# Wider attention items between the feed-forward matmuls of a fused encoder block

## What was changed

Attention items are no longer a fixed list but are drawn from an `Attention` object, which is told how many key tiles the next item may have. An item that `paced` puts directly behind an Fu unit (and not within four units of a down unit) may have BURST = 3; all others have 2. A rest of four tiles is cut into 2 and 2. In an item all scores come first (two banks for each tile, so six for three tiles), then the value products of the item ahead, then the exponentials as units of their own ("ex"), which is where the score banks go back into the queue. PT stays at 8 half-tiles, now used as a ring of 4 pairs. PV covers two or three tiles, waits for the exponentials of the first head of the pair, multiplies, then waits for those of the second head, and signals after every tile that it has read. The pacing model's costs of QK and PV are restated.

```diff
+BURST = 3
+NPAIR = 4
...
-def paced(main, side, limit, lo):
+def paced(main, a, limit, lo):
 
     out = []
     pe = act = dve = 0.0
-    todo = deque(side)
     gap = 9.0
+    down = False
     for p, unit in enumerate(main):
         c = cost(unit)
         pe += c[0]
@@ -84,51 +86,90 @@
         act = max(act, pe) + c[1] if c[1] else act
         dve = max(dve, act if unit[0] == "Fg" else pe) + c[2] if c[2] else dve
         out.append(unit)
-        if p < lo or not todo or max(act, dve) - pe > limit or gap < 1.7:
+        down = unit[0] == "D" or (down and unit[0] not in ("GA", "GB", "BA", "BB"))
+        if p < lo or a.over or max(act, dve) - pe > limit or gap < 1.7:
             continue
-        for u in todo.popleft():
+        wide = not down and unit[0] == "Fu" and p + 4 < len(main) and all(u[0] != "D" for u in main[p:p + 4])
+        for u in a.next(BURST if wide else 2):
             c = cost(u)
             pe += c[0]
             act = max(act, pe) + c[1] if c[1] else act
             dve = max(dve, pe) + c[2] if c[2] else dve
             out.append(u)
         gap = 0.0
-    return out, len(todo)
-
-
-def pace(main, side, lo=0):
-
-    for k in range(200):
-        out, left = paced(main, side, 0.05 * k - 2.0, lo)
-        if not left:
+    return out, a.over
+
+
+def pace(main, i, NT, lo=0):
+
+    for k in range(400):
+        out, over = paced(main, Attention(i, NT), 0.05 * k - 2.0, lo)
+        if over:
             return out
-    raise ValueError("no room for %d items" % left)
-
-
-def attention_items(i, NT):
-    t = i % NT
-    kts = list(range(0, 4 * t + 4, 2))
-    steps = [(hp, kt) for hp in range(4) for kt in kts]
-    items = []
-    turns = []
-    for n, (hp, kt) in enumerate(steps):
-        item = [("QK", i, hp, kt, 4 * (n % 2)), ("QK", i, hp, kt + 1, 4 * (n % 2) + 2)]
-        turn = turns.pop(0)[1] if turns and turns[0][0] <= n else None
-        if n:
-            hq, kq = steps[n - 1]
-            item.append(("PV", i, hq, kq, 4 * ((n - 1) % 2)))
-            if kq == kts[-1]:
-                item.append(("fin", i, hq))
-                turns.append((n + TURN, hq))
+    raise ValueError("no room for the items of %d" % i)
+
+
+class Attention:
+
+
+    def __init__(self, i, NT):
+        self.i = i
+        t = i % NT
+        self.diag = 4 * t
+        self.kts = list(range(4 * t + 4))
+        self.hp = 0
+        self.at = 0
+        self.pairs = 0
+        self.before = None
+        self.turns = []
+        self.step = 0
+        self.over = False
+
+    def next(self, size):
+
+        i, hp = self.i, self.hp
+        item = []
+        kts = ()
+        if hp < 4:
+            left = len(self.kts) - self.at
+            n = 2 if left == 4 else min(size, left)
+            kts = tuple(self.kts[self.at:self.at + n])
+            item += [("QK", i, hp, kt) for kt in kts]
+        turn = self.turns.pop(0)[1] if self.turns and self.turns[0][0] <= self.step else None
+        if hp == 4 and turn is None and self.before is None:
+            self.over = True
+            return item
+        late = []
+        if self.before:
+            hq, kq, sls = self.before
+            item.append(("PV", i, hq, kq, sls))
+            if kq[-1] == self.kts[-1]:
+                late.append(("fin", i, hq))
+                self.turns.append((self.step + TURN, hq))
+            self.before = None
+        if kts:
+            sls = tuple(2 * ((self.pairs + j) % NPAIR) for j in range(len(kts)))
+            self.pairs += len(kts)
+            item += [("ex", i, hp, kt, sl) for kt, sl in zip(kts, sls)]
+            self.before = (hp, kts, sls)
+            self.at += len(kts)
+            if self.at == len(self.kts):
+                self.at = 0
+                self.hp += 1
+        item += late
         if turn is not None:
             item.append(("yT", i, turn))
-        if kt >= 4 * t:
-            item += [("mk", i, hp, kt), ("mk", i, hp, kt + 1)]
-        items.append(item)
-    hq, kq = steps[-1]
-    items.append([("yT", i, h) for n, h in turns] +
-                 [("PV", i, hq, kq, 4 * ((len(steps) - 1) % 2)), ("fin", i, hq)])
-    items.append([("yT", i, hq)])
+        item += [("mk", i, hp, kt) for kt in kts if kt >= self.diag]
+        self.step += 1
+        self.over = self.hp == 4 and not self.before and not self.turns
+        return item
+
+
+def attention_items(i, NT):
+    a = Attention(i, NT)
+    items = []
+    while not a.over:
+        items.append(a.next(2))
     return items
...
-        if len(qk) == 2:
+        if len(qk) > 1:
...
-            m = pace(ahead + m[:lim], attention_items(i, NT), 1) + m[lim:]
+            m = pace(ahead + m[:lim], i, NT, 1) + m[lim:]
...
-    pt_free = [[] for _ in range(8)]
+    pt_free = [[] for _ in range(2 * NPAIR)]
...
         elif k == "QK":
-            i, hp, kt, sl = a
             u.b2, u.free2 = N.bank.popleft()
             take(u)
             u.pe = tick("pe")
-            u.pt = pt_free[sl] + pt_free[sl + 1]
+            T["QK", a] = u
+        elif k == "ex":
+            i, hp, kt, sl = a
+            q = T["QK", a[:3]]
+            u.banks, u.pe = [q.b2, q.b], q.pe
+            u.pt = [list(pt_free[sl]), list(pt_free[sl + 1])]
             if hp == 0 and kt < 4:
-                u.pt = u.pt + [T["Q", i, 3], T["ebl", i, 3]]
+                u.pt[0] += [T["Q", i, 3], T["ebl", i, 3]]
             u.e = [tick("a_exp"), tick("a_exp")]
-            give(u.b2, u.e[0])
-            give(u.b, u.e[1])
-            ready = [u.e[1]]
+            give(u.banks[0], u.e[0])
+            give(u.banks[1], u.e[1])
             T["PT", i, hp, kt] = (sl, u.e)
-            T["PT", sl] = ready
+            T["PT", sl] = [[u.e[0]], [u.e[1]]]
             T["explast", i] = u.e[1]
         elif k == "mk":
             i, hp, kt = a
             u.sl, u.e = T["PT", i, hp, kt]
             u.mask = [tick("v_mask"), tick("v_mask")]
-            T["PT", u.sl] = T["PT", u.sl] + [u.mask[1]]
+            T["PT", u.sl] = [[u.mask[0]], [u.mask[1]]]
         elif k == "PV":
-            i, hp, kt, sl = a
-            if kt == 0:
+            i, hp, kts, sls = a
+            if kts[0] == 0:
                 pv[0] = N.bank.popleft()
                 pv[1] = N.bank.popleft()
                 u.free = pv[0][1] + pv[1][1]
             else:
                 u.free = []
             u.banks = [pv[0][0], pv[1][0]]
-            u.pe = tick("pe")
-            u.ready = T["PT", sl] + T["PT", sl + 2]
-            for x in range(4):
-                pt_free[sl + x] = [u.pe]
+            u.ready = [[v for sl in sls for v in T["PT", sl][x]] for x in range(2)]
+            u.read = [[tick("pe") for sl in sls] for x in range(2)]
+            u.pe = u.read[1][-1]
+            for x in range(2):
+                for sl, v in zip(sls, u.read[x]):
+                    pt_free[sl + x] = [v]
             T["PVlast", i] = u.pe
             T["PV", i, hp] = u.pe
...
-    PT = sb("PT", [128, 8, 512], BF16)
+    PT = sb("PT", [128, 2 * NPAIR, 512], BF16)
...
             elif k == "QK":
-                i, hp, kt, sl = a
+                i, hp, kt = a
                 t = i % NT
                 q0 = max(kt - 4 * t, 0) * 128
                 pe.wait_ge(T["BQ", i, hp], *[T["K", i, h] for h in range(4)])
@@ -1309,18 +1355,17 @@
                                     rhs=QY[64 * x:64 * x + 64, hp, q0:512], start=True, stop=True)
                 last.then_inc(sem(u.pe), 1)
             elif k == "PV":
-                i, hp, kt0, sl = a
+                i, hp, kts, sls = a
                 t = i % NT
                 pe.wait_ge(*u.free)
                 pe.wait_ge(T.get(("one", i, 3)), *[T["V", i, s4] for s4 in range(4)])
-                pe.wait_ge(*u.ready)
                 for x in range(2):
-                    for kk in range(2):
-                        kt = kt0 + kk
+                    pe.wait_ge(*u.ready[x])
+                    for kt, sl, read in zip(kts, sls, u.read[x]):
                         for q in range(max(kt - 4 * t, 0), 4):
-                            last = e.matmul(ps[u.banks[x]][:, q * 65:(q + 1) * 65], lhsT=PT[:, sl + 2 * kk + x, q * 128:(q + 1) * 128],
+                            last = e.matmul(ps[u.banks[x]][:, q * 65:(q + 1) * 65], lhsT=PT[:, sl + x, q * 128:(q + 1) * 128],
                                             rhs=V[:, kt, 2 * hp + x, :], start=kt == 0 and q == 0, stop=kt == 4 * t + 3 and q == 3)
-                last.then_inc(sem(u.pe), 1)
+                        last.then_inc(sem(read), 1)
...
-            elif k == "QK":
+            elif k == "ex":
                 i, hp, kt, sl = a
                 q0 = max(kt - 4 * (i % NT), 0) * 128
                 act.wait_ge(u.pe)
-                act.wait_ge(*u.pt)
                 act.wait_ge(T["nb", i])
-                for x, b in ((0, u.b2), (1, u.b)):
+                for x, b in enumerate(u.banks):
+                    act.wait_ge(*u.pt[x])
```

(6 more changed lines are left out.)

## What the kernel has to compute

```python
def gated_linear_recurrence(q, k, v, logf):
    """S_t = diag(f_t) S_{t-1} + k_t v_t^T, o_t = S_t^T q_t, in chunkwise form."""
...
def forgetting_attention(q, k, v, f_logit, f_bias):
...
    logf = jax.nn.log_sigmoid((f_logit + f_bias).astype(jnp.float32))   # (B, S, H)
    cum = jnp.cumsum(logf, axis=1).transpose(0, 2, 1)                   # (B, H, S)
    scale = B_HEAD_DIM ** -0.5
    outs = []
    for blk in range(seq // Q_BLOCK):
        lo, hi = blk * Q_BLOCK, (blk + 1) * Q_BLOCK
        s = jnp.einsum('bhqd,bhkd->bhqk', qh[:, :, lo:hi], kh[:, :, :hi]).astype(jnp.float32) * scale
        s = s + cum[:, :, lo:hi, None] - cum[:, :, None, :hi]
        causal = (lo + jnp.arange(Q_BLOCK))[:, None] >= jnp.arange(hi)[None, :]
        p = jax.nn.softmax(jnp.where(causal, s, -jnp.inf), axis=-1)
        outs.append(jnp.einsum('bhqk,bhkd->bhqd', p.astype(dt), vh[:, :, :hi]))
...
def reference(x, c, w_ada, b_ada, w_in, fox_f_bias, lb_logits, hgrn_norm_w, w_branch_a, w_branch_b,
              w_out, ln1_w, ln1_b, w_ffn_gate, w_ffn_up, w_ffn_down, ln2_w, ln2_b):
...
        h = x * (1.0 + sc1) + sh1
        proj = h @ w_in[l]                                          # (B, S, N_IN)
        aq, af, ai, ag, bq, bk, bv, bf, gates = jnp.split(proj, splits, axis=-1)
        ya = hgrn2_mixer(aq, af, ai, ag, lower_bounds[l], hgrn_norm_w[l])   # (B, S, A_WIDTH)
        yb = forgetting_attention(bq, bk, bv, bf, fox_f_bias[l])          # (B, S, B_WIDTH)
        gate_a, gate_b = jnp.split(jax.nn.sigmoid(gates), N_BRANCH, axis=-1)
        merged = gate_a * (ya @ w_branch_a[l]) + gate_b * (yb @ w_branch_b[l])
        x = layer_norm(ALPHA * x + (1.0 + g1) * (merged @ w_out[l]), ln1_w[l], ln1_b[l])
        h = x * (1.0 + sc2) + sh2
        ffn = (jax.nn.silu(h @ w_ffn_gate[l]) * (h @ w_ffn_up[l])) @ w_ffn_down[l]
        x = layer_norm(ALPHA * x + (1.0 + g2) * ffn, ln2_w[l], ln2_b[l])
```

## The kernel as it stood

| | |
|---|---|
| median of 3 runs | 4591.28 us (4484.64 to 5167.52) |
| profiled execution, its own time | 4490.62 us |
| its span, slowest core (cores: 4461.8 to 4489.1) | 4489.1 us |
| TensorE busy | 4360.4 us (97%) |
| ScalarE busy | 2467.4 us (55%) |
| VectorE busy | 2224.1 us (50%) |
| GpSimd busy | 857.4 us (19%) |
| granted TensorE clock, mean of the core | 0.993 |
| chain that ended last | PE 87%, DMA 5%, DVE 2%, ACT 2% |

### Its profile

One profiled execution on the slowest core, in us unless ns is written; L12 is line 12 of the kernel. 1 busy time (PEld: TensorE's weight loads), 2 busy tenths in 40 slices (PEclk: granted clock), 3 DMA queues, 4 the chain that ended last, 5 costly groups with the idle time before them and its releaser, 6 DMA issues.

```text
span 4489.1 us, 89228 instructions; the slowest of 8 cores (4461.8 to 4489.1 us)
## 1 busy us (share of the span) xinstructions
PE 4360.4 (97%) x30236; PEld 2079.8 (46%) x30236; DVE 2224.1 (50%) x4024; ACT 2467.4 (55%) x4099; POOL 857.4 (19%) x956
## 2 busy tenths in 40 slices
PE   6799999999999999999999999999999999999998
PEld 3343444445444444444444444454444444444443
DVE  3465655545354453542646465554635436345354
ACT  3445463555657657578424335355464674856841
POOL 1121121303012030130121213030221302103031
PEclk9899999999999999999999999999999999999999
DMA  9999748454363543633646464644636336353354
GB/s 297 295 313 324 242 165 275 135 173 174 123 214 107 167 162 100 202 117 101 217 152 224 141 207 132 218 140 125 223 114 205 125 120 210 109 188 127 103 176 140
DMA packets 212278, 794.71 MB, mean 177 GB/s; under 512 B 24138, under 2 KB 24258, under 8 KB 198532
## 3 DMA queue, kind: packets, MB, share of 16 engines
q1 hardware_dynamic: 202436, 757.21, 51.5%
q0 software_dynamic: 9408, 31.79, 1.8%
HBM read 721.79 MB, written 67.13 MB: 176 GB/s over the span
## 4 chain that ended last, share of the span: by engine, by line
PE 87%; DMA 5%; DVE 2%; ACT 2%; issue 2%; SPq 1%; POOL 0%; DVEq 0%; ACTq 0%; POOLq 0%
PE ps L1289 25%; PE ps L1298 12%; PE ps L1197 9%; PE ps L1139 9%; PE ps L1194 7%; PE ps L1321 6%; PE ps L1308 6%; PE ps L1261 5%; PE ps L1271 5%; ACT PT L1437 1%; DMA V<-wts 1%; PE ps L1279 1%; DMA wts_s<-ring 1%; DMA KT<-wts 1%; DMA bc<-modrow 1%
## 5 line engine op out<-in xcount | busy, mean ns | idle before, releaser
L1437 ACT ACTIVATE PT<-ps,nb 128x512 bf16<-128x512 f32 (+3 forms) x2304 | 1312.3, 654 | 423.5 <-PE ps L1308 422.5
L1289 PE MATMUL ps<-h2T,ring 128*128 128x512 bf16 x5632 | 1285.9, 379 | 15.4 <-DVE TMP L1642 6.7
L1289 PEld LDWEIGHTS ps<-h2T,ring 128*128 128x128 bf16 x5632 | 524.7, 98 | 591.4 <-issue 26.3
L1298 PE MATMUL ps<-ring,G 128*128 128x512 bf16 x2816 | 649.2, 380 | 3.7 <-DMA ring<-wts_s 2.2
L1642 DVE SCALAR_TENSOR_TENSOR TMP<-TMP,ps 128x512 f32<-128x512 f32 x352 | 241.8, 687 | 710.2 <-ACT TMP L1429 710.1
L1197 PE MATMUL ps<-hT,ring 128*128 128x512 bf16 x2032 | 474.1, 382 | 3.8 <-DVE ring L1486 2.0
L1746 POOL TENSOR_SCALAR rstd<-mv 128x1 f32<-128x1 f32 x123 | 58.2, 473 | 2042.7 <-DVE mv L1606 2042.7
L1139 PE MATMUL ps<-hT,ring 128*128 128x512 bf16 x2000 | 444.3, 380 | 0.4 <-DVE ring L1486 0.4
L1298 PEld LDWEIGHTS ps<-ring,G 128*128 128x128 bf16 x2816 | 261.2, 98 | 286.3 <-issue 10.2
L1321 PEld LDWEIGHTS ps<-V,PT 128*128 128x128 bf16 x8448 | 289.6, 98 | 211.4 <-issue 208.4
L1429 ACT ACTIVATE TMP<-ps 128x512 f32<-128x512 f32 x352 | 210.7, 599 | 298.9 <-PE ps L1289 295.7
(11 more groups left out here) (200 smaller groups left out, 4179.9 us busy)
## 6 DMA issues: line engine op xcount, KB each, us to landing
ring<-wts_s SPq DMA_DIRECT2D x943, 512.0 KB, 4.5
KT<-wts SPq DMA_DIRECT2D x40, 1024.0 KB, 17.2
V<-wts SPq DMA_DIRECT2D x40, 1024.0 KB, 18.1
xres<-x SPq DMA_DIRECT2D x64, 512.0 KB, 9.4
y<-xres POOLq DMA_DIRECT2D x60, 512.0 KB, 8.5
G<-xT SPq DMA_DIRECT2D x112, 256.0 KB, 8.5
wts_s<-ring SPq DMA_DIRECT2D x56, 512.0 KB, 14.5
bc<-modrow SPq DMA_DIRECT2D x32, 512.0 KB, 8.3
```

Of the source, the lines that this page charges most:

```text
L1289: last = e.matmul(ps[u.b][:, :], lhsT=w[:, kc, (fc % 2) * 128:(fc % 2 + 1) * 128], rhs=h2T[:, kc, :], start=kc == 0, stop=kc == 7)
L1298: last = e.matmul(ps[u.b][:, :], lhsT=G[:, fc, s4 * 128:(s4 + 1) * 128], rhs=w[:, fc - 4 * g, :], start=fc == 0, stop=fc == 21)
L1437: e.activation(out=PT[:, sl + x, q0:512], in_=ps[b][:, q0:512], func=AF.Exp, bias=nb[:, kt, 2 * hp + x:2 * hp + x + 1]).then_inc(sem(u.e[x ...
```

## Expected

The prediction took TensorE to bound the kernel: 4487 us before, less 28 us for fewer switches, plus 80 us of bank waits, gave 4539 us, about 1.1% slower. It forecast 4538 us, with a range of 4480 to 4590 us.

## On the chip

The edit cost 1.4% of the run time.

| | before | after |
|---|---|---|
| lowest of 6 runs each | 4482.56 us | 4541.85 us |
| all 6 runs | to 5275.94, median 4842.28 us | to 5241.06, median 4744.77 us |
| ratio after / before of undisturbed runs | | 1.0136, 95% interval 1.0112 to 1.0160 |
| span of core 7 in the profiled execution | 4483.7 us | 4540.8 us |

The change makes the kernel 1.4% slower.

The account below looks back on a forecast made before the run.

Parts of the forecast that it names:

- TensorE bounds the kernel, so only its own stream and its waits count: Whole kernel: TensorE, busy 97% of the span at full clock, sets the end; only its stream or waits move it.
- The third tile waits for the banks of Fg and Fu just ahead: Three-tile items: scores could start at 3010.70, but Fu's bank is free only about 3011.15, after VectorE's multiply.
- About 0.45 us in nearly each of some 200 items, 80 us: Ahead of the third tile's scores: TensorE stands still about 0.45 us per item, some 80 us added.
- 28 us saved by fewer switches: Attention items: a three-tile item replaces one and a half, saving 0.14 us each, 28 us in some 200.
- Nothing for the value products that wait by head and the other signals: Value products within attention items: the sum 4487 - 28 + 80 us held no term for their waits by head or signals.
- The range of 4480 to 4590 us: Whole kernel's time: 4480 to 4590 us around 4538 us, with chance 0.84 of staying within 2%.
- the base: Whole kernel before the change: 4487 us, the undisturbed time to which savings and waits were applied.
- The other side: few wide items, or an early multiply, and 4460 us: Items behind Fu: few under full bank pressure, or an earlier multiply; switches and waits by head win 25 us: 4460 us.

## Afterwards

### Why the size came near and the range missed

The main cause of the 1.4% is a wait for a bank of PSUM. Eight banks go round in one queue and the value products hold two; an attention item of three key tiles (a wide item) takes all six others, and the last of them is that of the Fu unit, the feed-forward matmuls just ahead. TensorE stands still until VectorE's multiply has read it: 60.3 us in 119 waits ahead of the third tile's scores and 6.7 us in 23 ahead of value products, on core 7, where the kernel before had none. Three runs show it: with the third tile's scores moved behind the value products the wait fell to 3.9 us and the time from 1.0136 to 1.0050 of before; with items of two tiles and all else as changed there was no such wait and the time was 0.9972; with the wide items behind Fg, whose bank comes free later because a tanh stands ahead of its multiply, there were 74 waits of 1.16 us, and the time was 1.0182 with 78 wide items in place of 149.

Point by point:

- *TensorE bounds the kernel, so only its own stream and its waits count.* Right: the clock did not move, and the 57 us that core 7 took longer are 49 us more of idle time and 8 us more of busy time of TensorE.
- *The third tile waits for the banks of Fg and Fu just ahead.* Right, in the trace instruction by instruction: multiply 3043.16 to 3043.85, scores on at 3044.00. The Trainium skill says, in Perfetto Trace Analysis, Optimization Strategy, that the same gap repeating on the engine that should be saturated can mean too little PSUM for the next tile; the trace agrees, with 119 gaps of 0.51 us on the mean ahead of the same line.
- *About 0.45 us in nearly each of some 200 items, 80 us.* The product came near by luck, as both factors were off in opposite directions. The order list has 149 items of three tiles, not 200: the pacing puts 62 items behind Fg and 222 behind down units, where they keep two tiles, and the two blocks with t = 1 have 0 and 3 of them, the later ones 8 to 18 each. Each pause cost 0.65 us, not 0.45: 0.15 us and not 0.05 us passed from VectorE's end to TensorE's start, and the third tile, alone after a pause, took 0.32 us and not 0.22. 119 x 0.65 = 77 us, and 23 items whose value products waited instead add some 0.32 us each, 7 us.
- *28 us saved by fewer switches.* Over-sized. A wide item without a pause takes 0.76 + 0.74 = 1.50 us, one and a half narrow ones 1.5 x 1.04 = 1.56 us, and each item also costs the dense matmuls ahead of it 0.09 us (1.82 against 1.73 us for eight). That is 0.10 us per wide item, not 0.14, and 16 us in 149.
- *Nothing for the value products that wait by head and the other signals.* Missed: with two tiles at most the rest of the change saved 12 us by the ratio and 8.9 us on core 7, where the idle time ahead of the value products fell by 6.7 us.
- The sum with the measured terms is 77 + 7 - 16 - 9 = 59 us (56 with 12 for the last); core 7 took 4540.8 - 4483.7 = 57 us more. The forecast was 52 us, 1.1%. The mechanism of the loss was right and the sum near, the second in part because the savings by switches were over-sized by about as much as the term put at nothing was worth.
- *The range of 4480 to 4590 us.* The median of the six executions after, 4744.77 us, lies above it, while the lowest, 4541.85 us, is 4 us from the 4538 us forecast. The step that failed is the base: the prediction took 4487 us as the time of before and gave the range the width of the mechanism alone, although the three times then known reached 5167.52 us, with a median of 4591.28 us. What the measurement showed in its place: six executions of the unchanged kernel took 4482.56 to 5275.94 us with a median of 4842.28 us, 355 us over that base, six times what the change costs.
- *The other side: few wide items, or an early multiply, and 4460 us.* The first came true in part (149 for 200), the second did not. With the measured terms and no wait the sum would be 16 + 12 = 28 us under before, some 4460 us as named, but in 119 of 149 items the multiply frees the bank only after the third tile wants it, and in 23 more only after the value products do.

What stays open: with the third tile behind the value products, 29 us for its own switch, 16 and 9 us saved and 4 us of waits left give 8 us over before. Core 7 took 11 us more, which leaves 3 us; the ratio of 1.0050 says 22 us (10 to 35), which leaves some 14 us. One of the six executions behind that ratio took 4539.29 us, the other five 4505.41 to 4511.68 us, and those five alone are 16 us over the mean of before. What makes up the difference is not explained. Items of three tiles with the full bank supply and no extra switch were not tried, since the banks for them are not there.

### What to carry to other kernels

Before widening a burst on the bounding engine, count the buffers that it takes against those that go round: once a burst takes all of them, it waits for the consumer of the work just ahead, and that latency (here 0.24 us to start, 0.69 us to run, 0.15 us back) comes due in nearly every burst, here in 142 of 149. The saving to set against it is the cost of a switch, 0.1 us for each wide item here, six times less than the pause. Where a burst has a part that needs no buffer, putting it ahead of the one that needs the last buffer hides the latency, but price the switch that this adds; and give a range of times the width of the executions seen, not only that of the mechanism.

### What was not expected of the hardware

- A recorded idle time under-states a pause of TensorE: 0.47 us in the record, 0.65 us from start to start. Part is the modelled end of the matmuls ahead (0.60 us recorded for four that take 0.54 us when others follow), and 0.10 us is the slower third tile.
- The two score matmuls of one key tile (64 rows each, 512 columns) took 0.22 us as the third pair in a row and 0.32 us alone after a pause. Put between value products and dense matmuls they cost the item 0.42 us: 0.32 us for themselves and 0.10 us more for the value products ahead (0.84 against 0.74 us for 24).
- The Trainium skill, TensorEngine Tiling (Array Packing), PSUM Bottleneck, says that dividing the array into tiles speeds up the matmuls and not the reading of PSUM. The trace agrees: the two 64-row matmuls fill two banks in 0.22 us, as long as one dense matmul of 512 columns takes for one bank (1.73 / 8), while ScalarE's exponential takes 3.73 / 6 = 0.62 us for each of these banks and its tanh 0.60 us for the bank of a dense unit.
